# The last two expert gathers of a PEER layer: expert 30 gathered whole, expert 31 as a down row and an up row

**Profile.** The page is one execution under the profiler, slowest core; times in us unless marked ns, Lnnn a source line. Parts: engine busy times, 40 slices in busy tenths (PEclk is TensorE's granted clock), DMA queues, the critical chain, the costliest instruction groups (busy, mean ns, idle before and its releaser), DMA issues.

```text
span 193.1 us, 2157 instructions; the slowest of 8 cores (190.4 to 193.1 us)
## 1 busy us (share of the span) xinstructions
PE 100.0 (52%) x844; PEld 52.9 (27%) x844; DVE 88.3 (46%) x215; ACT 39.4 (20%) x72; POOL 48.3 (25%) x43
## 2 busy tenths in 40 slices
PE   0049989999997655344227001674034430443852
PEld 0037977874443322112003000121001110111521
DVE  1027797200126500983340889884443535343451
ACT  0154927213232311041005012100000000000031
POOL 1000270400000000287330003533534434347000
PEclk9999999999999999975555555555555555555885
DMA  5999999999999999999999999999999999999940
GB/s 143 260 299 341 322 339 346 329 328 365 326 338 350 339 345 343 322 374 322 317 321 338 334 345 321 329 348 339 343 355 336 346 345 334 343 341 331 268 168 27
DMA packets 9090, 61.11 MB, mean 317 GB/s; under 512 B 1012, under 2 KB 1140, under 8 KB 2168
## 3 DMA queue, kind: packets, MB, share of 16 engines
q0 software_dynamic: 4896, 33.56, 51.2%
q1 hardware_dynamic: 3320, 21.12, 32.7%
q10 hardware_dynamic: 864, 6.31, 10.1%
HBM read 60.85 MB, written 0.13 MB: 316 GB/s over the span
## 4 chain that ended last, share of the span: by engine, by line
DMA 63%; PE 18%; POOL 7%; issue 5%; ACT 3%; DVE 2%; POOLq 1%; another core or an unknown queue 1%; ACTq 0%; DVEq 0%
DMA ring<-in_experts,expert 37%; DMA ring<-in_stream 20%; DMA ring<-in_experts,late_rows 5%; POOL ring L335 5%; PE psum L702 4%; PE psum L783 2%; PE psum L763 2%; PE psum L764 2%; PE psum L765 2%; POOL lo L272 1%; POOL ring L345 1%; ACT hi L370 1%; POOLq L76 1%; ACT squares_keys L379 1%; DVE ring L653 1%
## 5 line engine op out<-in xcount | busy, mean ns | idle before, releaser
L702 PE MATMUL psum<-ring,spread 128*32 128x256 f32 x256 | 30.2, 617 | 59.9 <-DVE spread L660 57.7
L335 POOL DMA_INDIRECT ring<-in_experts,expert x30 | 35.6, 1187 | 96.8 <-PE psum L702 55.7
L653 DVE SCALAR_TENSOR_TENSOR ring<-ring,x_wide 128x1024 f32<-128x1024 f32 x32 | 39.0, 1227 | 36.6 <-DMA ring<-in_experts,expert 35.2
L702 PEld LDWEIGHTS psum<-ring,spread 128*32 128x32 f32 x256 | 9.2, 153 | 79.8 <-DVE spread L660 73.2
L450 ACT ACTIVATE gelu<-dots,stats 128x2 f32<-128x2 f32 (+1 forms) x17 | 5.0, 295 | 79.6 <-DVE ring L653 79.6
L702 PE MATMUL psum<-ring,ffn_T 128*32 128x256 f32 x128 | 10.1, 432 | 11.5 <-DMA ring<-in_stream 11.0
L272 POOL TENSOR_TENSOR lo<-ring,hi 128x1024 fp32r<-128x1024 f32 x3 | 7.2, 2398 | 29.8 <-ACT hi L370 29.8
L717 PE MATMUL psum<-h_T,ring 128*128 128x256 f32 x16 | 5.5, 516 | 12.4 <-DVE h_T L495 12.4
L370 ACT ACTIVATE hi<-ring 128x1024 fp32r<-128x1024 f32 x7 | 7.3, 1053 | 4.4 <-DMA ring<-in_stream 2.5
L522 DVE TENSOR_REDUCE stats<-psum 128x2 f32<-128x512 f32 x1 | 0.7, 692 | 16.2 <-PE psum L804 16.2
L702 PEld LDWEIGHTS psum<-ring,ffn_T 128*32 128x32 f32 x128 | 3.5, 117 | 17.0 <-DMA ring<-in_stream 14.7
(11 more groups left out here) (163 smaller groups left out, 148.3 us busy)
## 6 DMA issues: line engine op xcount, KB each, us to landing
ring<-in_stream SPq DMA_DIRECT2D x18, 1024.0 KB, 21.3
ring<-in_stream ACTq DMA_DIRECT2D x5, 1024.0 KB, 32.0
x_cols<-in_all_T ACTq DMA_DIRECT2D x1, 1038.0 KB, 11.1
squares_keys<-in_keys SPq DMA_DIRECT2D x2, 512.0 KB, 14.1
ring<-in_stream SPq DMA_DIRECT2D x2, 512.0 KB, 19.9
ring<-in_experts,expert POOLq DMA_INDIRECT x30, 11.8
out_x<-x_att SPq DMA_DIRECT2D x1, 128.0 KB, 1.7
ring<-in_experts,late_rows POOLq DMA_INDIRECT x4, 11.4
```

The costliest lines, as they stand in the source:

```text
L335: pool.indirect_dma_start(ring[:, 2 * home(g):2 * home(g) + 2, :].rearrange("p a d -> p (a d)"), None, experts, bass.IndirectOffsetOnAxis( ...
L653: dve.scalar_tensor_tensor(down_of(g), down_of(g), 1.0, x_wide[:, :, :].rearrange("p c n -> p (c n)"), ALU.mult, ALU.mult, accum_out=dots[ ...
L702: done = pe.matmul(target[c * OWN:(c + 1) * OWN, :], left, rows[:, c * QUARTER:(c + 1) * QUARTER], start=start, stop=stop)
```

**Starting point.**

| what | value |
|---|---|
| time, median of 3 runs | 195.0 us (194.44 to 195.42) |
| span of the profiled execution, slowest core (core 2) | 193.1 us |
| spans of the 8 cores | 190.4 to 193.1 us |
| busy: PE, DVE, ACT, POOL | 52%, 46%, 20%, 25% |
| bytes of the gather queue | 33.56 MB, 51.2% of 16 engines' span |
| DMA, mean over the span | 317 GB/s |
| chain that ended last: DMA, PE, POOL | 63%, 18%, 7% |

**Reference program.**

```python
eidx = jnp.take_along_axis(cidx, pos, axis=-1)
g = jax.nn.softmax(top_s, axis=-1).astype(xc.dtype)
u = expert_down[eidx]
act = jax.nn.gelu(jnp.einsum("chkd,cd->chk", u, xc), approximate=False)
vv = expert_up[eidx]
return jnp.einsum("chk,chkd->cd", g * act, vv)
...
return rmsnorm(x, final_norm_g)
```

**Modification.** Gathers 0 to 30 are now all issued whole by the same loop; only expert 31 is gathered as a down row and an up row. The down row of 31 is issued when gather 27 has landed (before: the down rows of 30 and 31 at the landing of 26, the up rows at the landing of 27), and its up row follows it with no wait of its own. Dots, gelus and shares of 30 and 31 are still made one by one, by the new constant `ALONE`.

```diff
@@ -32,7 +32,8 @@
 SPLITS = 3
 GATHERS = ROUNDS * TOPK
 HOMES = RING // 2
-LATE = 2
+LATE = 1
+ALONE = 2
 GROUP = 2
 AHEAD = 4
 DEPTH, DEPTH_FROM = 4, 12
@@ -55,7 +56,7 @@
 
 def share_of(g):
 
-    late = GATHERS - LATE
+    late = GATHERS - ALONE
     return g // GROUP if g < late else late // GROUP + g - late
 
 
@@ -345,7 +346,6 @@
                 pool.indirect_dma_start(
                     down_of(GATHERS - LATE + i), None, halves,
                     bass.IndirectOffsetOnAxis(ap=late_rows[:, 0, i:i + 1], axis=0)).then_inc(late_down[i], 16)
-            wait_down(pool, GATHERS - LATE - DEPTH + 1)
             for i in range(LATE):
                 pool.indirect_dma_start(
                     up_of(GATHERS - LATE + i), None, halves,
@@ -461,9 +461,9 @@
             score_round(1)
             gate_round(1)
             act.preload_act_table(ACT.Gelu)
-            for g in range(AHEAD, GATHERS - LATE, GROUP):
+            for g in range(AHEAD, GATHERS - ALONE, GROUP):
                 gelu_group(g)
-            for g in range(GATHERS - LATE, GATHERS):
+            for g in range(GATHERS - ALONE, GATHERS):
                 gelu_group(g, 1)
             act.preload_act_table(ACT.Sqrt)
             act.wait_ge(up_used, GATHERS)
```

**Estimate beforehand.** The gather queue was taken to bound the kernel, its end following the last up row and last dot. Later landing order (0.55 us later) against faster packets (0 to 1.0 us earlier) gave +0.2 us: 195.2 us, range 194.2 to 196.3.

**Outcome.** New time over old: 1.0044, so close to no change.

| | before | after |
|---|---|---|
| time, median of 22 runs each | 195.04 us (194.21 to 196.03) | 196.0 us (195.19 to 197.07) |
| span of the profiled execution, slowest core | 193.1 us (core 2) | 194.2 us (core 1) |
| spans of the 8 cores | 190.4 to 193.1 us | 192.0 to 194.2 us |
| busy: PE, DVE, ACT, POOL | 52%, 46%, 20%, 25% | 54%, 44%, 20%, 25% |
| DMA, mean over the span | 317 GB/s | 315 GB/s |

The changed kernel takes 1.0044 times the time of the kernel before, 95% interval 1.003 to 1.0058: 0.9 us slower by this ratio (0.96 us by the medians), a small loss that the runs resolve.

A forecast was written before the change was run, and what follows sets the result against it.

The forecast's parts named there:

- The forecast of no change that matters: Whole kernel: 195.2 us, range 194.2 to 196.3; chances 0.14 faster by over 0.5%, 0.64 within, 0.22 slower.
- the sum: Last sum at the kernel's end: 0.4 us earlier with the full packet gain, 0.55 later with none; put at +0.2 us.
- The issues hardly move, and the wait taken away buys nothing: Gather queue: one issue of about 1 us goes where the queue is full; up half of 31 stays near 177.18.
- Fewer short packets bring the landings 0 to 1.0 us earlier: Late gathers: 338 GB/s against 254 with half rows; expert 30's 1.05 MB takes 3.1 instead of 4.1 us.
- The dot of 31 starts at the landing of its down row: End of gather queue: dot of 31 starts near 185.4 with full packet gain, 186.4 with none; last sum 1.78 us behind.
- The loss of the early place in the queue: Landing order: down 31 comes third, where up 30 was; last sum could start near 188.3 instead of 187.74, 0.55 us later.
- The way to be much slower: Last sum: no packet gain, half clock (1.08 us) on all cores, about 196.1 us; slower by over 0.5% had chance 0.22.

**Why the prediction was right in its verdict and short in its size.**

**The main cause.** The change made the kernel 0.9 us slower (196.0 against 195.04 us, ratio 1.0044, interval 1.003 to 1.0058) because it makes the dot product of expert 31 so late that it no longer runs in the shadow of the last transfers. As a mean of the cores that dot starts 5.28 us behind the dot of 29 instead of 4.16: its down row now comes third in the queue instead of second, and when it has landed, VectorE is still at the dot and the shares of 30, which come later than before. It is followed by 1.84 us to the last sum (the last eight matmul passes), and by 2.85 us to the end of a table load on ScalarE that the squares of the final norm must wait for. Cutting this one dot from 1.22 to 0.42 us (a quarter of its columns) took the changed kernel from 1.0044 to 0.9992 of the kernel before, and the same cut in the kernel before gave 1.0007, nothing.

**The forecast of no change that matters, 195.2 us in 194.2 to 196.3.** The time, 196.0 us, lies in the range and the ratio within 0.5%, but it is a resolved loss at the upper end: +0.9 us where the sum said +0.2.

**The issues hardly move, and the wait taken away buys nothing.** This held. As a mean of the cores the down and the up row of 31 were issued 5.25 and 3.69 us ahead of the dot of 29; before, the two up rows were issued 5.68 and 3.70 us ahead of it. The last issue did not move, and nothing waits for it any more: the up row of 31 landed a mean of 0.93 us ahead of the last sum (6.18 against 7.11 us behind the dot of 29).

**Fewer short packets bring the landings 0 to 1.0 us earlier.** The last up row landed 6.18 instead of 6.65 us behind the dot of 29, 0.47 us earlier. That is the middle of the span, but by luck, for the rate under it does not hold. The step took 254 GB/s (from 181 to 182 us) as what half rows cost. Three microseconds on, on the same core of the kernel before, the DMA moved 340 GB/s at a busy share of 0.84, and there only half rows were left: gather 29, the last whole one, had landed before its dot at 180.59.

```profile
184.00:185.00 1.00, 0.59 (x3) 0.19 (x1) 1.00 (x2) 0.00 (x0) 0.00 (x0) 1.00 0.84 340
```

The means of the cores say the same for the three microseconds behind the start of the dot of 29. The four kernels that gather 30 and 31 in halves moved 277 (the kernel before), 295, 290 and 302 GB/s, and the three that gather 30 whole moved 299 (the changed kernel), 275 and 284. No gain from whole rows shows. With all four late rows still in 4 KB halves, only in the new order, the last one landed at 6.36. Where the 0.47 us come from stays open. They were of no use, since the last transfer no longer sets the end.

**The dot of 31 starts at the landing of its down row, third in the queue, and the last sum follows between 0.4 us earlier and 0.55 us later.** The last sum came 0.33 us later (7.11 against 6.78). Before, the dot of 31 at 4.16 us and the 1.84 us behind it would have allowed a last sum at 6.00, so 0.78 us were to spare; the dot moved by 1.12. The loss of the early place in the queue is a right mechanism: with the order alone changed and every half landing by itself, the dot of 31 started at 5.14 us, nearly as late as at 5.28. But the dot does not start at the landing, and here the step failed. As a mean of the cores the down row of 31 had landed at 4.96 us, and its dot started 0.32 us later, at 5.28. In six of the eight cores it starts 1.70 or 1.71 us behind the dot of 30. That is the dot of 30 itself (1.23 us), 0.36 us in which VectorE waits for the gelu of 30, and the shares of 30 (0.19 us), which the program puts ahead of the dot of 31. Before, the dot of 30 came 1.45 us earlier (2.08 against 3.53), on its own down half; now it waits for its whole 8 KB row. On core 1 the down row of 31 had landed at 187.0 (176.97 + 10.0) and its dot started at 187.34.

An estimate from these means shows what each part is worth. Had the dot of 31 started at its landing, the last sum would have come at 4.96 + 1.84 = 6.80 us, where it was before (6.78), and the squares of the final norm, which follow the dot by 2.88 us in the changed kernel, at 7.84 instead of 7.53. So about 0.3 of the 0.63 us by which the squares moved come from the place in the queue, and about 0.3 from standing behind the dot and the shares of 30. No kernel was run with the shares of 30 behind the dot of 31, so this split is not shown by an experiment.

The Trainium skill, page "DMA: Bandwidth & Descriptors", section "Why a DMA increments its semaphore by 16 and not by 1", says that only the full count means that all data of a transfer has landed and that a value on the way does not tell which bytes have. Every kernel here waits for the full count, and the traces are in keeping with it: the dot of 30 started 3.53 us behind the dot of 29 with the whole row as one transfer, and 2.23 us behind it in the same byte order with a down half that landed by itself.

**The other step that failed: the sum stopped at the start of the last matmuls.** What comes behind was taken as fixed to them. It isn't. Behind the last gelu ScalarE loads the table for the final square root, 1.28 us. Before, it ended 0.51 us ahead of the squares. The last sum moved by only 0.33 us, but the dot of 31 moved by 1.12, and the load hangs on the dot. So the load used up its 0.51 us and then held the squares back: they start 1.05 us behind the last sum instead of 0.75. With the load left out of the changed kernel this is 0.77, and 0.70 or 0.71 in six of the eight cores. This rests on the traces: by the times, leaving the load out lowered both kernels nearly alike, by 0.0021 and 0.0017 of the ratio, and that can't tell them apart. The account of the measured tail is 0.33 (last sum) + 0.30 (the load) + 0.08 (the rest of the norm; its small matmul took 0.58 or 0.59 instead of 0.38 us in five cores, before in two) = 0.71 us, of 0.9 us in the times. The remaining 0.2 us is not assigned. The row that was missing in the forecast stood in the trace of the kernel before, with 187.06 as its start and 1.28 us as its length.

The Trainium skill, page "ScalarE: Activation LUTs", section "What ACT_TABLE_LOAD costs", measures about 1283 ns for the load itself, the same for every set; the trace's 1.28 us agrees. It adds about 1380 ns for a drain, 2.66 us in all; the changed kernel's last gelu ends at 188.90, the load runs from 188.92, and the squares start at 190.21, so no such second part shows on this path, and here the measurement decides.

**The way to be much slower, the late last sum at the half clock.** It did not come: in seven of eight cores of the changed kernel the last eight passes took 0.64 us, in one 1.08 us, just as before. That the measured 196.0 us lies so near to the 196.1 us of this way is chance: the loss came by the dot of 31 and the table load.

**What to carry to other kernels.**

When the last pieces of work are ordered, follow every engine to the end, not only the one that waits last now: here two things ran in the shadow of the last transfers, a dot product with 0.8 us to spare and a table load with 0.5 us, and one move of 1.1 us used up both. The operand with the longest work behind it belongs early in the queue; a last transfer that lands sooner behind it (0.5 us here) gives nothing. Look also at what an engine's program puts ahead of the last piece: here the down row of 31 lay ready for 0.3 us while VectorE waited for the gelu of 30 and made its shares. Putting that dot first was not tried. To find out who sets the end, shorten one piece of work in both kernels: a cut that helps only the changed one names the cause.

**What the runs showed of the hardware.**

A dot product over 256 columns took 0.42 us and over 1024 columns 1.22 us on VectorE, each with the 0.08 us in which its accumulator is read. With one quarter of the columns it keeps a third of the time.
